# A hybrid decoder layer: attention with its compressed branch batched over four heads, and all value products as plain f32 on two 64-column tiles of TensorE

### What does this kernel compute?

```python
s = jnp.einsum('bgrqd,bgnd->bgrqn', qi, ck) * scale          # compressed keys: 63 of them
p_c = masked_softmax(s, cmp_end[None, :] <= t[:, None])
o_c = jnp.einsum('bgrqn,bgnd->bgrqd', p_c.astype(dt), cv)
...
s = jnp.einsum('bgrqd,bgqkd->bgrqk', qi, ksel) * scale       # selected blocks
p_s = masked_softmax(s, smask[:, :, None])
o_s = jnp.einsum('bgrqk,bgqkd->bgrqd', p_s.astype(dt), vsel)
...
p_w = masked_softmax(s, wmask)                               # sliding window of 512
o_w = jnp.einsum('bgrqk,bgkd->bgrqd', p_w.astype(dt), vwi)
...
o = (gates[..., 0:1] * unblock(o_c) + gates[..., 1:2] * unblock(o_s)
     + gates[..., 2:3] * unblock(o_w))
```

### Which lines change?

The values are kept once, in f32 (`av`, `cv`); their low parts and both halves of the probabilities are gone. All 148 key tiles take the same path: four transposes, one copy to f32 (`ptf`, four buffers), and two plain f32 products. Each of the two has 64 stationary columns (the values) and 256 moving columns (two heads); the first writes rows 0 to 63 of bank 7, the second rows 64 to 127, which places it on the other 64 columns of the array. The transposes are written in the order of heads 0, 2, 1, 3, so that bank 7 ends with the heads where the output projection wants them, and swap and addition fall away. `nsah` and `nsal` are taken straight from bank 7; the next pass's first value product waits for `nsal_done` in place of `csum_done`.

The compressed branch is handled once for four heads. All its scores are formed in slot 1 of the pass (twelve small products ahead of the next transposes). VectorE takes four maxima in one instruction, subtracts them into an SBUF tile (`csub`), and ScalarE takes all 4 x 63 exponentials at once, in place. VectorE then sums, guards, inverts, multiplies by the gates and scales all four heads with one instruction each, spread over slots 2 to 4. The window's exponential signals for itself. New waits: TensorE's window scores of head 1 wait for `csub_done`, and from query tile 4 on, where the window reaches into the bank of the compressed scores, ScalarE's first window exponential waits for it too.

```diff
-        av2 = a.put("av2", [P, 2, NT, G, 2 * HD], F32R)
+        av = a.put("av", [P, 2, NT, G, 2 * HD], F32)
...
+        NPT = 4
+        ptf = a.put("ptf", [P, NPT, 2, 2 * P], F32)
...
+                    if i == 1 and t >= WIN_T:
+                        act.wait_ge(csub_done, CSUB0 + v + 1)
+                    ins = nc.scalar.activation(pr[:, S:S + w], s_[:, 0:w], ACT.Exp, bias=nb[:, m:m + 1],
+                                               accum_out=den[:, q, 1:2])
+                    ins.then_inc(exp_done, 1)
+                    if i == 1:
+                        act.wait_ge(csub_done, CSUB0 + v + 1)
+                        at = S + (WIN_T + 1) * P
+                        nc.scalar.activation(prob[:, v % 2, :, at:at + NCMP], csub[:, :, 0:NCMP], ACT.Exp).then_inc(cexp_done, 1)
...
-                if whole(turn):
-                    mm = nc.tensor.matmul(out_, vals.bitcast(F32), ptw[0:w, at], start=first, stop=last)
-                else:
-                    nc.tensor.matmul(out_, vals, pth[0:w, at], start=first, stop=False)
-                    mm = nc.tensor.matmul(out_, vals, ptl[0:w, at], start=False, stop=last)
+                if j == 0 and v:
+                    pe.wait_ge(nsal_done, v)
+                vals = cv[:, g_] if br == 2 else av[:, br, kt, g_, 0:HD]
+                for b_ in range(2):
+                    mm = nc.tensor.matmul(ps[b_ * HD:(b_ + 1) * HD, 7, 0:2 * P], vals, ptf[0:w, at, b_],
+                                          start=(j == 0), stop=(j == len(tiles) - 1))
                 mm.then_inc(pv_done, 1)
...
-            def p_low(st):
-                at = place_of[st]
-                w = key_tiles(st[1])[st[2]][3]
-                dve.wait_ge(tr_h, turns_of[st] + 1)
-                low(ptl[0:w, at], ps[0:w, turn_bank(st), :], pth[0:w, at]).then_inc(tr_l, 1)
...
-            def add_parts(st):
...
+                c_ = cmpst[:, v % 2]
+                scores = s_[:, 5 * P:5 * P + RG * HD].rearrange("p (r n) -> p r n", r=RG)[:, :, 0:NCMP]
+                maximum = mark(nc.vector.reduce_max(c_[:, C_MAX], scores, AX_X, negate=True))
+                nc.vector.reduce_max(nb[:, m:m + 1], s_[:, 0:w], AX_X, negate=True).then_inc(nb_done, 1)
                 dve.wait_ge(dve_chain, maximum)
+                chain(nc.vector.tensor_scalar(c_[:, C_BIAS], c_[:, C_MAX], -FLOOR * SCALE, None, ALU.min))
...
+                nc.vector.tensor_tensor(csub[:, :, 0:NCMP], scores, bc(c_[:, C_BIAS].rearrange("p (r o) -> p r o", o=1), [P, RG, NCMP]),
+                                        ALU.add).then_inc(csub_done, 1)
```

More of the change, by code:

```diff
@@ L228, in build @@
         ckx = a.put("ckx", [P, G * NCMP + 2], F32R)
[L229 to L233, removed]
+        cv = a.put("cv", [NCMP, G, HD], F32)
+        nb = a.put("nb", [P, 4], F32)
+        den = a.put("den", [P, 4, 2], F32)
+        rd = a.put("rd", [P, 4, 2], F32)
+        cmpst = a.put("cmpst", [P, 2, 5, RG], F32)
+        C_MAX, C_BIAS, C_DEN, C_RD, C_BY = range(5)
+        csub = a.put("csub", [P, RG, HD], F32)
         assert a.at <= 229344, a.at
@@ L493, in plan_attention @@
                     slots[base + per * x // len(tail)].append(st)
-                slots[base + per - 1].append(("sum", v))
-                slots[base + per].append(("combine", v))
+                slots[base + per - 1].append(("close", v))
                 if v + 1 < NV:
@@ L526, in low_of @@
         def low_of(n):
-            return sum(not (st[0] == "turn_q" or whole(st)) for st in turn_list[:n])
+            return sum(st[0] == "turn_ret" for st in turn_list[:n])
         def turn_bank(st):
@@ L1070, in _ @@
                     {"split_q": q_split_high, "turn_q": q_turned, "turn_p": p_high, "turn_ret": ret_high,
-                     "sum": swap, "combine": nsa_high}.get(st[0], skip)(st)
+                     "close": nsa_high}.get(st[0], skip)(st)
                 if n < 2 * RG * NV:
@@ L1556, in _ @@
                     out_product(n, k)
-            pe.wait_ge(csum_done, NV)
+            pe.wait_ge(nsal_done, NV)
             pe.wait_ge(tr_l, low_of(len(turn_list)))
@@ new lines, in cmp_tiles, with cmp_guard, cmp_invert @@
+            def cmp_tiles(v):
+                at = S + (WIN_T + 1) * P
+                return prob[:, v % 2, :, at:at + NCMP]
+            def cmp_guard(v):
+                c_ = cmpst[:, v % 2]
+                dve.wait_ge(cexp_done, CEXP0 + v + 1)
+                chain(nc.vector.reduce_sum(c_[:, C_DEN], cmp_tiles(v), AX_X))
+                return mark(nc.vector.tensor_scalar(c_[:, C_DEN], c_[:, C_DEN], 1e-30, None, ALU.max))
+            def cmp_invert(v, guarded):
+                c_ = cmpst[:, v % 2]
+                dve.wait_ge(dve_chain, guarded)
+                return mark(nc.vector.reciprocal(c_[:, C_RD], c_[:, C_DEN]))
@@ L2053, in _ @@
                 k_swapped(e)
-            for i in range(2):
-                dve.wait_ge(kh_done, 3 + i)
-                low(av2[:, i, :, :, HD:], gd(vraw[:, :, i]), av2[:, i, :, :, 0:HD]).then_inc(kl_done, 1)
             dve.wait_ge(ckh_done, 1)
@@ L2067, in _ @@
                 k_swapped(e)
-            dve.wait_ge(cvh_done, CVH0 + 1)
-            low(cv2[:, :, HD:], ps[0:NCMP, 1, P:2 * P].rearrange("p (g d) -> p g d", g=G), cv2[:, :, 0:HD]).then_inc(cvl_done, 1)
             for n, slot in enumerate(slots):
-                lows = [st for st in slot if st[0] in ("turn_p", "turn_ret") and not whole(st)]
                 behind = n // 2 - 1
```

162 lines of the change are left out of this document (70 added, 92 removed).

### What did one profiled run look like?

How to read it: one execution, slowest core, us unless ns; L and a number is a source line. 1 busy time by engine, 2 the same in 40 slices (tenths; PEclk the granted TensorE clock), 3 DMA queues, 4 the chain that set the end, 5 groups by cost and what they waited for, 6 DMA issues and landing times.

```text
span 1665.2 us, 22096 instructions
## 1 busy us (share of the span) xinstructions
PE 1618.7 (97%) x8190; PEld 1324.3 (80%) x8190; DVE 1014.2 (61%) x1860; ACT 625.0 (38%) x1174; POOL 77.9 (5%) x126
## 2 busy tenths in 40 slices
PE   8999999999889999999999999999999999999997
PEld 6888888889656776678888888888888888888885
DVE  7834555665799998854355555565656556556432
ACT  6115343445677777742222212221221122124221
POOL 0111211121000000000000000000000000000000
PEclk9999999999799999999999999999999999999999
DMA  6433242245000000060111111211121121122000
GB/s 221 140 97 112 88 127 85 84 122 180 23 17 14 14 14 1 7 234 0 62 54 59 55 38 38 76 38 38 40 74 38 38 65 48 38 76 102 26 39 38
DMA packets 53243, 110.60 MB, mean 66 GB/s; under 512 B 13104, under 2 KB 22320, under 8 KB 53168
## 3 DMA queue, kind: packets, MB, share of 16 engines
q1 hardware_dynamic: 45744, 85.47, 15.3%
q0 software_dynamic: 7424, 24.12, 4.3%
HBM read 89.65 MB, written 19.92 MB: 66 GB/s over the span
## 4 chain that ended last, share of the span: by engine, by line
PE 91%; DVE 5%; issue 2%; ACT 2%; DMA 0%; DVEq 0%; POOLq 0%; POOL 0%; SPq 0%; ACTq 0%
PE ps L1588 27%; PE ps L1202 15%; PE ps L1204 15%; PE ps L1203 15%; PE ps L1317 4%; PE ps L1491 3%; PE ps L1445 2%; PE ps L1451 2%; PE ps L1575 1%; PE ps L1207 1%; PE ps L1493 1%; PE ps L1494 1%; PE ps L1370 1%; PE ps L1453 1%; DVE nb L1982 0%
## 5 line engine op out<-in xcount | busy, mean ns | idle before, releaser
L2141 DVE TENSOR_TENSOR h<-h,ps 128x512 f32<-128x512 f32 x336 | 224.3, 686 | 138.0 <-PE ps L1204 136.2
L1588 PE MATMUL ps<-htl,wuh 128*128 128x512 f32 x672 | 206.9, 389 | 0.0
L1588 PE MATMUL ps<-hth,wul 128*128 128x512 f32 x672 | 206.9, 389 | 0.0
L1588 PE MATMUL ps<-hth,wuh 128*128 128x512 f32 x672 | 206.9, 389 | 0.0
L1202 PE MATMUL ps<-wh,xth 128*128 128x512 f32 (+1 forms) x448 | 185.2, 413 | 7.5 <-DVE wl L1722 7.5
L1204 PE MATMUL ps<-wh,xtl 128*128 128x512 f32 (+1 forms) x448 | 170.4, 380 | 0.0
L1203 PE MATMUL ps<-wl,xth 128*128 128x512 f32 (+1 forms) x448 | 169.4, 378 | 0.0
L1146 ACT ACTIVATE ffh<-ffa 128x1024 fp32r<-128x1024 f32 x22 | 23.3, 1061 | 358.4 <-DVE ffa L2168 358.4
L1588 PEld LDWEIGHTS ps<-hth,wul 128*128 128x128 f32 x672 | 126.2, 188 | 26.2
L1588 PEld LDWEIGHTS ps<-hth,wuh 128*128 128x128 f32 x672 | 126.1, 188 | 26.2
L1588 PEld LDWEIGHTS ps<-htl,wuh 128*128 128x128 f32 x672 | 126.1, 188 | 26.2
(11 more groups left out here) (273 smaller groups left out, 3145.4 us busy)
## 6 DMA issues: line engine op xcount, KB each, us to landing
wuraw<-in_w_up SPq DMA_DIRECT2D x44, 512.0 KB, 5.0
wraw<-in_w_in SPq DMA_DIRECT2D x48, 256.0 KB, 3.3
proj_d<-stage POOLq DMA_DIRECT2D x48, 256.0 KB, 2.3
wdraw<-in_w_down SPq DMA_DIRECT2D x22, 512.0 KB, 3.6
rin<-proj_d POOLq DMA_DIRECT2D x32, 256.0 KB, 4.2
xraw<-in_xt SPq DMA_DIRECT2D x16, 256.0 KB, 5.4
owraw<-in_w_out SPq DMA_DIRECT2D x8, 512.0 KB, 5.7
h<-in_x SPq DMA_DIRECT2D x1, 4096.0 KB, 16.6
```

What stands on the lines that cost most here:

```text
L1588: mm = nc.tensor.matmul(ps[:, 2 * part + half, :], w_, x_[:, k, half * 512:(half + 1) * 512], start=(k == 0 and i == 0), stop=(k == NK - 1 ...
L2141: nc.vector.tensor_tensor(hh, hh, ps[:, 4 + o_ % 4, :], ALU.add).then_inc(dn_add, 1)
```

### What were the times without the change?

| | before |
|---|---|
| median of 3 runs | 1665.51 us |
| the profiled execution | 1667.16 us |
| its span, first to last instruction | 1665.2 us |
| TensorE (PE) busy | 1618.7 us, 97% |
| VectorE (DVE) busy | 1014.2 us, 61% |
| ScalarE (ACT) busy | 625.0 us, 38% |
| GpSimd (POOL) busy | 77.9 us, 5% |
| mean granted TensorE clock | 0.991 of full speed |

### What happened to the run time?

Run time went down by 0.87%.

| | before | after |
|---|---|---|
| median | 1665.39 us (1665.14 to 1666.44, 4 runs) | 1650.55 us (1650.22 to 1650.66, 4 runs) |
| the profiled execution | 1667.16 us | 1650.22 us |
| its span | 1665.2 us | 1648.4 us |
| idle time of TensorE in the attention | 21.6 us | 11.5 us |
| VectorE busy in the attention | 273.2 us | 202.2 us |

The changed kernel is faster: a ratio of 0.9913, 95% interval 0.9899 to 0.9927, or 14.8 us between the medians. The side was right, the gain was twice as large as forecast, and of the steps behind it two were wrong in opposite directions.

What follows compares the result with a forecast made beforehand. TensorE, busy 97% of the span, was taken to set the pace. Value products +3.7 and waits -11 gave -7.3 us; 1667.16 - 7.3 - 1.65 = 1658.2 us, own range 1651 to 1671, with rivals 1618 to 1692.

Steps and rivals of the forecast that it cites:

- The side and the place: Attention: faster, 1658.2 us (chance of faster 0.51), with most of the waits given back early.
- Passes of a tile: Value products on TensorE: second passes overlap first ones only partly, three passes remain, 0.645 us a tile.
- Price of shape: TensorE around the 64-column value products: no price for changing array shape; the 16 compressed tiles keep their 0.36 us.
- Their sum: All 148 tiles' value products on TensorE: 99.9 us after against 96.2 before, +3.7 us.
- a price for each change of shape: Rival: 132 value-product tiles pay 0.36 us each, 47.5 us; chance 0.22, of which fully side by side 0.06, 1667 us.
- What the waits give back: TensorE's idle time in the attention: -11 us, bounds 0 and -21, with 7 of 11.9 us early.
- the late wait: Third stretch, TensorE idle mostly behind the retention output's low part: 1 of 4.6 us given back.
- an early clock well off 0.83: Sign of being wrong: TensorE's mean granted clock in the attention's first 70 us departing from 0.83; no size given.

Runs made afterwards that it cites:

- e3: Changed kernel with both products of a tile on the same first 64 columns, so nothing can overlap: 1713.37 us.
- e9: Changed kernel with the values standing twice, so both products of a tile have 128 columns and nothing overlaps: 1682.23 us.
- e5: Changed kernel with the transposition of the retention output moved from the first place of the tail to its middle: 1645.47 us.
- e4: Changed kernel with all tails in groups of two tiles, transposes first, then the products of the two tiles before: 1650.35 us.
- e6: e5 with tails in groups of two tiles from the tail of pass 8 on: 1636.25 us.
- e12: Changed kernel with VectorE's subtraction put back for 82 tiles, value product and PSUM bank waiting for it, result unused: 1654.40 us.
- e2: Kernel before with only the compressed branch batched, value products as before: 1655.54 us.

### Why was the prediction right, and where not?

- **The side and the place.** Right. The gain is where the recorded waits were, in the early passes, and the late ones stay bound by TensorE.
- **Passes of a tile.** Wrong. "Issue stays in program order" gave three passes, 0.645 us. The first passes of both products start together, and e3 confirms two passes by taking the overlap away. The step that failed went from the starts in the earlier trace rows, which show products on the same columns, to products on different ones; no row spoke for it. The Trainium skill, "TensorE: Matmul & The Clock Gate", Part 3, has matmuls start and end strictly in program order; the trace agrees so far as the starts are those of instructions, but not if the rule is applied to the two passes of an f32 product, as I did: both first passes begin at 600.11, both second passes some 0.27 us later.
- **Price of shape.** Wrong. I took "no price" from the 63-column transposes; the 63-row product beside them, 0.36 us in and out, was the row to take, being a product. Measured: 0.30 us a stay, 39 us in all. The Trainium skill, "TensorEngine Tiling (Array Packing)", Tiling Modes, says that changing the mode drains TensorE. The trace agrees for 64-column products in that there is a price, 0.30 us (e9 against the changed kernel), with weights that are not loaded ahead; the 63-column transposes show none of it.
- **Their sum.** Right in size, by luck. Forecast +3.7. By the count above the changed kernel spends 104.1 us. Before it was 96.2 plus 16 x 0.36 = 5.8 for the 63-row tiles, 102.0; I had assumed that these keep their price on top, and they don't. So +2.1. In passes 8 to 14, with the products of 79 tiles, TensorE's busy time rose by 2.0, which carried to 148 tiles would be +3.7; the count may be some 1.6 too low.
- **The rival that came nearest** was "a price for each change of shape" with full overlap. I gave it 0.06 and 1667 us. Its passes were right; its price was too high (0.36, on 132 tiles on top of the old ones), and it lacked the clock.
- **What the waits give back.** Right: -11 forecast, idle time fell from 21.6 to 11.5 us, -10.0; 7.7 of them in the first eight passes. Between 412 and 482 us the idle time fell from 11.9 to 6.4 us (about 5 were forecast). The wait for the compressed exponential is gone and that for the retention's low part has stayed, as forecast. That the late wait was worth only 1 us was about right for this change (TensorE is 1.8 us less idle in passes 8 to 14), but e5 shows 5 us lying there for an edit of one place. VectorE's 272.5 us fell to 202.2 (forecast about 210).
- **The term that was missing** is the clock. I read the mean of 0.83 in the earlier trace rows and gave it no price, though I named an early clock well off 0.83 as a sign of being wrong; between 412 and 482 us it is now 0.93. By the estimate above 5.7 us came back from it. +2.1 - 10.0 - 5.7 = -13.6, against -18.4 us in the attention of the two profiled executions, from which these terms are read; 4.8 us aren't attributed. Part of them may be waits that the records hide, since a wait is listed only once the last result is out; that was not measured. Between the medians the difference is 14.8 us, and by the executions at a like clock the clock's part of it is nearer 3 us than 5.7. Of the 7.5 us by which the forecast fell short, the clock explains some 3 to 5.7; the rest stays open.
- **What stays open.** That the clock stays up because TensorE idles less is suggested by the stretches ahead of each fall and by e4, where longer waits go with a lower clock, but it is not shown: no run changed the clock alone, the kernel before reaches a mean of 0.994 in some executions too, and e5 and e6, whose programs are the same up to pass 8, stand at 0.82 and 0.86 in passes 0 to 3 of their profiled executions. With VectorE fully back (e12) the new products still stand 2.1 us better than the old ones (e2) in passes 0 to 3 (37.8 against 39.9 us); the lower clock of e2 there (0.83 against 0.86) can be part of it.

### What carries over to other kernels?

A product that uses part of the array can run beside another one, but entering and leaving that shape costs TensorE a fixed time; count the stays, not the tiles, and put products of one shape next to each other, where the scores can bear the wait. Where an engine idles early in a stage, look at its granted clock too: waits that go give back their own time and may, as it seems here, give back time of work that ran at the lower clock. Compare several executions before the clock's part is put down to a change. An operation that is taken off a helper engine counts only in the passes where that engine is on the chain: the same 56 us of VectorE were worth 3.7 us here, and one subtraction in the wrong place of its queue was worth 5.

### What was not expected of the hardware?

- Two plain f32 products on the two halves of the array run pass beside pass: of four records two start together, the other two some 0.27 us later.
- Not everything that leaves columns unused pays: transposes with 63 columns pay nothing (0.11 us each in the earlier trace rows), products with 64 columns 0.30 us a stay, of which 0.14 falls on the neighbours. Whether the operation makes the difference or 63 columns in place of 64, no run separates.
